# One of four dense blocks gets its gates by adding transfers, and the query work ahead of it is reordered

## The chip, the cores and the metric

The kernel runs on one core of a Trainium2 chip. The metric is device time in microseconds (us) of one execution, as the median of several runs. A profiled execution also gives a span (first to last instruction) and a trace of every engine.

## The reference

One layer of a hybrid block on 1024 tokens of width 1024, all in float32: two token mixers (an SSD and an HGRN2) with a common projection, an output projection, and a feed-forward part that picks experts by product keys. Only the last matters here:

```
q = (xt @ w_query).reshape(t, 8, 2, 128)                      # 8 heads, two halves
s = einsum('thpd,hpnd->thpn', q, sub_keys)                    # 128 keys per half
s_top, i_top = top_k(s, 16)
cand = s_top[:, :, 0, :, None] + s_top[:, :, 1, None, :]      # 16 x 16 sums
c_top, c_idx = top_k(cand.reshape(t, 8, 256), 16)
expert = idx1 * 128 + idx2                                    # one of 16384
gate = softmax(c_top)
hid = gelu(einsum('td,thkd->thk', xt, u_table[expert])) * gate
out = einsum('thk,thkd->td', hid, v_table[expert])
```

Each token has 8 x 16 = 128 chosen experts with a gate each.

## The kernel before

Tokens are handled in eight blocks of 128. The program is a row of stages, each a function with one instruction stream per engine and a barrier at its end: the input norm and `ssd`, then `hgrn`, then `mix_out` (the output projection, the norm, and the choice of experts for blocks 0 to 3), then `peer`.

**The dense half.** Blocks 0 to 3 are computed against all 16384 experts: `peer` walks all of `u_cols` and `v_rows` and multiplies the activations by a dense gate matrix `sel` in DRAM, laid out as [batch of 64 tokens, first key, second key, token], which is zero except for the 128 gates of each token. Blocks 4 to 7 are the gathered half: their rows come by indirect DMA from `u_rows` and `v_rows`, issued by GpSimd (POOL).

**How `sel` is made.** `peer` begins with a loop over `M_GROUPS` = 128 groups of four tokens. For a group VectorE (DVE) writes two one-hot tiles (`hot`, L1806 and L1810: first key compared with a row of counts, and second key compared and multiplied by the gate), TensorE (PE) multiplies them for each token (L1612), ScalarE (ACT) copies the product into one of four staging tiles (L1688, L1691). SP stores a staging tile when a batch of 64 tokens is full, 16 stores of 2 MB. One staging tile is the buffer of the gathered rows, so the gathers begin when its last store has landed; then the main loop of 512 slots runs to the end. Before the loop over the groups, PE turns blocks 4 and 5 (`turn_x`, L1586, copied out by ACT at L1670), then the chosen experts and gates of dense blocks (`turn_picks`, L1594). At groups 4 and 6 PE runs the query and the score of step 16 (`DS`), the first of the gathered half; DVE chooses experts from them after groups 24 and 72.

**The order in `mix_out`.** A loop over the eight blocks `b`, written out by hand for every engine. `HEADS_IN` says which routing steps a block holds: none for blocks 0 and 1, three for each of blocks 2 to 6, and step 15 for block 7. Step `i` is head `i % 8` of dense blocks 0 and 1 (`i` < 8) or 2 and 3, and has two units, one for each block of 128 tokens. PE runs `multiply` (the projection, L1204), `turn_x` and `turn_y` (transposes), `query(i)` (L1215) and `score(i)` (L1226). ACT copies queries and scores out (`query_out`, L1276, `score_out`, L1281) and takes the exponentials (`gates`, L1285). DVE adds the projection to the residual (L1374) and then runs `route` for each unit: L1021 to L1070, and the gates of the unit before at L1075 and L1076. SP loads the weights of a step (`wk_of`, two buffers, queries and keys in one transfer) and the residual `x`, in one queue. POOL scales the mixer's output once (L1335) and then has nothing to do until `peer`.

**`hgrn`** begins with ACT copying the first head's pieces (L786), which starts a chain of ACT and DVE work that PE waits for, while SP loads the next head's weights (L726).

## Time and profile before

| | us |
|---|---|
| median of 3 runs (3871.81 to 3885.21) | 3879.66 |
| profiled execution | 3892.64 |
| its span | 3890.9 |
| PE busy, x12044 | 3551.9 (91%) |
| DVE busy, x6934 | 2925.1 (75%) |
| ACT busy | 1016.8 (26%) |
| POOL busy, x1102 | 1211.6 (31%) |

The profiled execution took 1.7 us more than its span. A row of the timeline gives the start, the duration, the engine, the line and the tiles; in square brackets stand the idle time of that engine just before it and what ended it. Of the page, the DMA line reads 3 or less of ten until slice 19 of 40 and 9 from there on: the first half of the program moves little data, the main loop of `peer` moves nearly all of it.

### The profile page before, as it was taken

The numbers are of one execution on the slowest core, as the hardware profiler recorded it, in microseconds if no ns is written. First come the engines' busy times: TensorE is split into PE (matmuls) and PEld (weight loads), VectorE is DVE, ScalarE is ACT, GpSimd is POOL, SyncE is SP. The second block draws the span as 40 slices with busy tenths as digits, with TensorE's granted clock in tenths as the row PEclk, the third lists the DMA queues.
The fourth block names the chain that finished last, engine by engine and source line by source line (L and its number), as shares of the span: only waits on it lengthen the run. The fifth ranks groups of instructions, "written<-read, shape, count | busy, mean of one in ns | idle before, by whom it ended". The sixth has DMA issues, their size and how long they took to land.

```text
span 3890.9 us, 40738 instructions
## 1 busy us (share of the span) xinstructions
PE 3551.9 (91%) x12044; PEld 2052.8 (53%) x12044; DVE 2925.1 (75%) x6934; ACT 1016.8 (26%) x2525; POOL 1211.6 (31%) x1102
## 2 busy tenths in 40 slices
PE   7999979999969898666899999999999999999997
PEld 4666757777764556455444444434444444444433
DVE  2466757777760788899588878887889888888887
ACT  3333334444441212233111111111221111111111
POOL 1000000000000000000365555555556555555554
PEclk9999989999969999899999999999999999999999
DMA  3101000110012112033999999999999999999997
GB/s 104 33 28 33 1 22 22 32 32 22 22 45 88 67 60 72 30 160 144 354 353 344 377 373 371 332 356 360 374 360 371 368 375 366 356 349 386 358 362 267
DMA packets 294371, 829.61 MB, mean 213 GB/s; under 512 B 22449, under 2 KB 130097, under 8 KB 283953
## 3 DMA queue, kind: packets, MB, share of 16 engines
q0 software_dynamic: 147456, 536.94, 36.9%
q1 hardware_dynamic: 77008, 236.36, 16.0%
q10 hardware_dynamic: 69728, 54.27, 4.3%
q8 instruction: 71, 1.16, 0.1%
q14 instruction: 108, 0.88, 0.1%
HBM read 789.73 MB, written 37.75 MB: 213 GB/s over the span
## 4 chain that ended last, share of the span: by engine, by line
PE 41%; DMA 10%; DVE 5%; issue 2%; ACT 0%; SPq 0%; DVEq 0%; POOLq 0%
PE peer_ps_o L1645 22%; PE peer_ps_d L1631 14%; DMA route_ut<-in_u_cols 5%; DMA peer_mt<-sel 3%; PE peer_ps_q L1566 3%; PE peer_ps_o L1612 2%; DVE peer_mt L1810 2%; DVE peer_mt L1806 1%; DMA peer_ur<-in_u_rows,peer_index 1%; DVE Y L1846 1%; DVE peer_ur L1835 0%; DMA sel<-peer_ur 0%; DVE route_hit L1068 0%; DVE peer_chosen L1070 0%; PE peer_ps_s L1575 0%
## 5 line engine op out<-in xcount | busy, mean ns | idle before, releaser
L1534 POOL DMA_INDIRECT peer_ur<-in_u_rows,peer_index x512 | 594.2, 1160 | 1368.5 <-DMA sel<-peer_ur 694.3
L1631 PE MATMUL peer_ps_d<-hnT,route_ut 128*128 128x512 f32 x2048 | 909.5, 601 | 61.0 <-DMA route_ut<-in_u_cols 60.1
L1631 PEld LDWEIGHTS peer_ps_d<-hnT,route_ut 128*128 128x128 f32 x2048 | 387.2, 192 | 563.9 <-issue 451.5
L1846 DVE SCALAR_TENSOR_TENSOR Y<-peer_vr,peer_hid,Y 128x1024 f32<-128x1024 f32 x512 | 657.5, 1284 | 9.3 <-DMA peer_vr<-in_v_rows,peer_index 9.2
L1835 DVE SCALAR_TENSOR_TENSOR peer_ur<-peer_ur,Y 128x1024 f32<-128x1024 f32 x512 | 626.6, 1224 | 30.8 <-DMA peer_ur<-in_u_rows,peer_index 30.8
L1541 POOL DMA_INDIRECT peer_vr<-in_v_rows,peer_index x512 | 557.4, 1089 | 166.0 <-issue 155.1
L1645 PE MATMUL peer_ps_o<-hnT,Y 128*128 128x512 f32 x1024 | 468.5, 599 | 33.8 <-DVE Y L1822 25.9
L1645 PE MATMUL peer_ps_o<-peer_va,Y 128*128 128x512 f32 x1024 | 467.3, 600 | 0.0
L1645 PEld LDWEIGHTS peer_ps_o<-hnT,Y 128*128 128x128 f32 x1024 | 194.5, 191 | 283.3 <-issue 250.9
L1645 PEld LDWEIGHTS peer_ps_o<-peer_va,Y 128*128 128x128 f32 x1024 | 197.7, 193 | 250.0 <-issue 249.5
L1822 DVE TENSOR_TENSOR Y<-Y,peer_mt 128x512 f32<-128x512 f32 x128 | 88.8, 694 | 290.4 <-ACT Y L1699 161.8
L1699 ACT ACTIVATE Y<-peer_ps_d 128x512 f32<-128x512 f32 x128 | 76.4, 597 | 726.8 <-PE peer_ps_d L1631 691.0
L1706 ACT ACTIVATE peer_act_out<-peer_dots 128x2 f32<-128x2 f32 x256 | 51.2, 200 | 773.0 <-DVE peer_ur L1835 696.3
L375 PE MATMUL ssd_ps_piece<-hnT,w_group 128*128 128x512 f32 x512 | 228.3, 599 | 6.9 <-ACT ssd_raw L459 5.1
L1204 PE MATMUL mo_ps_h<-mo_w,mo_yT 128*128 128x512 f32 x512 | 223.9, 595 | 1.1 <-DVE Y L1374 1.1
L1612 PE MATMUL peer_ps_o<-peer_mt 128*128 128x128 f32 x1024 | 149.7, 292 | 78.2 <-issue 77.0
L1331 POOL IOTA mo_count_u<- 128x128 uint32 x1 | 0.2, 235 | 641.4 <-POOLq L655 641.4
L744 PE MATMUL hg_ps_piece<-hnT,hg_w 128*128 128x512 f32 x448 | 199.2, 598 | 0.0
L748 PE MATMUL hg_ps_piece<-hg_w,hnT 128*128 128x256 f32 x896 | 198.0, 379 | 0.0
L1612 PEld LDWEIGHTS peer_ps_o<-peer_mt 128*128 128x128 f32 x1024 | 129.7, 199 | 98.5 <-issue 98.4
L748 PEld LDWEIGHTS hg_ps_piece<-hg_w,hnT 128*128 128x128 f32 x896 | 168.1, 190 | 21.7
L357 POOL TENSOR_TENSOR ssd_awide<-ssd_a,ones 128x512 f32<-128x512 f32 x32 | 33.8, 1055 | 451.4 <-PE ssd_ps_rows L420 402.6
(262 smaller groups left out, 4712.8 us busy)
## 6 DMA issues: line engine op xcount, KB each, us to landing
route_ut<-in_u_cols SPq DMA_DIRECT2D x128, 512.0 KB
peer_va<-in_v_rows SPq DMA_DIRECT2D x16, 2048.0 KB
hnT<-in_v_rows SPq DMA_DIRECT2D x16, 2048.0 KB
peer_mt<-sel ACTq DMA_DIRECT2D x64, 512.0 KB
route_wk<-in_w_route ACTq DMA_DIRECT2D x14, 1152.0 KB
route_wk<-in_w_route SPq DMA_DIRECT2D x10, 1152.0 KB
hnT<-in_w_route SPq DMA_DIRECT2D x8, 1152.0 KB, 5.1
w_group<-in_w_ssd SPq DMA_DIRECT2D x16, 512.0 KB, 4.1
```

The costliest lines, as they stand in the source:

```text
L375: mm = nc.tensor.matmul(bank, w[:, k, i * P:(i + 1) * P], hnT[:, half, k, :], start=(k == 0), stop=(k == KT - 1))
L744: mm = nc.tensor.matmul(bank, w[:, kt, p * P:(p + 1) * P], hnT[:, half, kt, :], start=(kt == 0), stop=(kt == KT - 1))
L748: mm = nc.tensor.matmul(bank[:, 0:2 * P], hnT[:, half, kt, cols(p - 2)], w[:, kt, 2 * P:4 * P], start=(kt == 0), stop=(kt == KT - 1))
L1204: mm = nc.tensor.matmul(ps_h[:, half, :], yT[:, k, :], w[:, k, half * 512:(half + 1) * 512], start=(k == 0), stop=(k == MT - 1))
L1534: pool.indirect_dma_start(ur[:, r % RING, :], None, u_rows, bass.IndirectOffsetOnAxis(ap=index[:, r // TOPK % 4, r % TOPK:r % TOPK + 1], a ...
L1541: pool.indirect_dma_start(vr[:, r % RING, :], None, v_rows, bass.IndirectOffsetOnAxis(ap=index[:, r // TOPK % 4, r % TOPK:r % TOPK + 1], a ...
L1566: mm = nc.tensor.matmul(ps_q[:, p, :], wq[:, k, p * P:(p + 1) * P], xg[:, k, :], start=(k == 0), stop=(k == KT - 1))
L1612: mm = nc.tensor.matmul(ps_o[:, j % 2, q * P:(q + 1) * P], hot_a[j % 2][:, q, :], hot_b[j % 2][:, q, :], start=True, stop=True)
L1631: mm = nc.tensor.matmul(ps_d[:, e % 2, :], ut[:, e % 2, k, :], xT[:, k, :], start=(k == 0), stop=(k == KT - 1))
L1645: mm = nc.tensor.matmul(ps_o[:, o % OB, :], ht(e, tb), v_tile(e, half), start=(j == 0), stop=(j == GE - 1))
L1835: nc.vector.scalar_tensor_tensor(out=ur[:, s, :], in0=ur[:, s, :], scalar=1.0, in1=Y[:, b, D:MIX], op0=ALU.mult, op1=ALU.mult, accum_out=d ...
L1846: nc.vector.scalar_tensor_tensor(out=hb, in0=vr[:, s, :], scalar=hid[:, c:c + 1], in1=hb, op0=ALU.mult, op1=ALU.add).then_inc(comb_done, 1)
```

## The change

Dense block 0 (2 of the 8 batches of `sel`) is no longer built by one-hot products. `sel` for it is set to zero early in `hgrn` by two transfers that ACT issues from a zero tile that POOL fills. In `mix_out`, once the experts and the gates of a head of block 0 are known, POOL issues 16 indirect transfers that each add one gate per token to `sel` (128 pieces of 4 bytes each); a head waits for the transfers of the head before it. DVE works out the place in `sel` for them. The loop over groups in `peer` has 96 groups for the other three dense blocks.

In `mix_out` the weights of a step come in two transfers, queries and keys, each as soon as its buffer is free, and `x` is loaded in another place of the queue; the first score of a block goes ahead of its second query; for blocks 2 and 3 the second `turn_x` goes behind the second half of the projection; and the turns of blocks 4 and 5 and the query and score of step 16 move from `peer` to the end of `mix_out`, ACT's copies ahead of the last gates.

```diff
+MB = DB - 1
 # hgrn
+        @block.gpsimd
+        def _(pool):
+            nc.gpsimd.memset(zero[:], 0.0).then_inc(zero_ready, 1)
+            pool.wait_ge(sel_zeroed, 16 * (P // SELB))
...
+            act.wait_ge(zero_ready, 1)
+            for batch in range(P // SELB):
+                act.dma_start(sel[batch].rearrange("a i t -> a (i t)").rearrange("a (r c) -> a r c", c=512),
+                              zero[:].unsqueeze(1).to_broadcast([P, KEYS * SELB // 512, 512])).then_inc(sel_zeroed, 16)
             for p in range(HG_PIECES):
                 first_out(0, p)
 # mix_out, SP
-                for i in HEADS_IN[b - 1] if b else []:
-                    if i + 2 < DS:
-                        sp.wait_ge(R.scores_made, i + 1)
-                        sp.dma_start(wk_of[i % 2], w_route[(i + 2) % PH]).then_inc(R.wk_in[i % 2], 16)
+            def load_queries(i):
+                need(sp, R.q_made, i - 1)
+                sp.dma_start(wk_of[i % 2][:, 0:WQ], w_route[i % PH, :, 0:WQ]).then_inc(R.wq_in[i % 2], 16)
+
+            def load_keys(i):
+                need(sp, R.scores_made, i - 1)
+                sp.dma_start(wk_of[i % 2][:, WQ:WK], w_route[i % PH, :, WQ:WK]).then_inc(R.keys_in[i % 2], 16)
...
+            for b in range(NB):
+                now, late = HEADS_IN[b], late_head(b - 1)
+                if late is not None and late + 2 <= DS:
+                    load_keys(late + 2)
+                if now and now[0] + 2 <= DS:
+                    load_queries(now[0] + 2)
+                if b + 1 < NB:
+                    load_x(b + 1)
...
 # mix_out, PE
-                if 1 <= b <= DB:
+                if 1 <= b <= 2:
                     turn_x(b - 1, 1)
                 if now:
                     query(now[0])
                 multiply(b, LATE).then_inc(product, 1)
+                if 3 <= b <= DB:
+                    turn_x(b - 1, 1)
                 if b + 1 < NB:
                     turn_y(b + 1, LATE)
-                if len(now) == 3:
-                    query(now[1])
                 if now:
                     score(now[0])
                 if len(now) == 3:
+                    query(now[1])
                     query(now[2])
                     score(now[1])
+            for b in range(DB, DB + 2):
+                turn_x(b, 0)
+                turn_x(b, 1)
+            query(DS)
+            score(DS)
 # mix_out, ACT
+            for b in range(DB, DB + 2):
+                x_copy(b, 0)
+                x_copy(b, 1)
+            query_out(DS)
             gates(DU - 1)
+            score_out(DS)
 # mix_out, POOL
+            pool.wait_ge(sel_zeroed, 16 * (P // SELB))
+            for h in range(PH):
+                pool.wait_ge(R.routed, 2 * h + 1)
+                pool.wait_ge(R.gated, 2 * h + 1)
+                need(pool, R.scattered, 16 * TOPK * h)
+                for k in range(TOPK):
+                    pool.indirect_dma_start(sel.rearrange("q a i (t o) -> (q a i t) o", o=1),
+                                            bass.IndirectOffsetOnAxis(ap=sel_index[:, h, k:k + 1], axis=0),
+                                            R.picks[D_GATE][:, h * TOPK + k:h * TOPK + k + 1], None,
+                                            compute_op=ALU.add).then_inc(R.scattered, 16)
+            pool.wait_ge(R.scattered, 16 * TOPK * PH)
 # mix_out, DVE
-                route_experts(nc, dve, own, R, n, R.picks[D_CHOSEN][:, pick_place(n)]).then_inc(R.routed, 1)
+                if unit_block(n) < DB - MB:
+                    own.now(route_experts(nc, dve, own, R, n, chosen[:]))
+                    nc.vector.tensor_scalar(sel_index[:, unit_head(n), :], chosen[:], float(SELB), base[:],
+                                            ALU.mult, ALU.add).then_inc(R.routed, 1)
+                else:
+                    route_experts(nc, dve, own, R, n, R.picks[D_CHOSEN][:, pick_place(n)]).then_inc(R.routed, 1)
 # peer
-        M_GROUPS = DB * P // 4
+        M_GROUPS = MB * P // 4
-        HALVES = 2 * DB * P // SELB
+        HALVES = 2 * MB * P // SELB
-        LATE_PICKS = {40: 2, 72: 3}
-        QUERY_AT, ROUTE_AT = 4, (24, 72)
+        LATE_PICKS = {40: 2}
+        ROUTE_AT = (24, 60)
...
-            for r in range(4):
-                turn_x(r)
             turn_picks(0)
             turn_picks(1)
             for j in range(M_GROUPS):
                 if j in LATE_PICKS:
                     turn_picks(LATE_PICKS[j])
-                if j == QUERY_AT:
-                    query(DS)
-                if j == QUERY_AT + 2:
-                    score(DS)
```

In PE's order behind the projection of block 2 (`mo_ps_h` with `mo_yT`), before the change (`mo_ps_q` is a query, `mo_ps_s` a score, `mo_ps_x` a turn of the block before, `mo_ps_y` a turn of the next block):

```order
L1204 MATMUL mo_ps_h<-mo_w,mo_yT 128x512 x16
L1186 MATMUL mo_ps_y<-ident,Y 128x128 x8
L1215 MATMUL mo_ps_q<-hnT,route_wk 128x256 x16
L1226 MATMUL mo_ps_s<-hnT,route_qs 128x128 x4
L1215 MATMUL mo_ps_q<-hnT 128x256 x16
L1226 MATMUL mo_ps_s<-route_wk,route_qs 128x128 x4
```

The same place on PE in the changed kernel:

```order
L1245 MATMUL mo_ps_h<-mo_w,mo_yT 128x512 x16
L1227 MATMUL mo_ps_y<-ident,Y 128x128 x8
L1268 MATMUL mo_ps_s<-hnT,route_qs 128x128 x4
L1257 MATMUL mo_ps_q<-hnT,route_wk 128x256 x16
L1257 MATMUL mo_ps_q<-hnT 128x256 x16
L1268 MATMUL mo_ps_s<-route_wk,route_qs 128x128 x4
```

The first score of the block now stands ahead of the second query. The order shows x16 and x4 where the trace counts x32 and x8.

At the end of `mix_out` and the start of `peer` (the two branches lie between them), PE before the change:

```order
L1204 MATMUL mo_ps_h<-mo_w,mo_yT 128x512 x16
L1226 MATMUL mo_ps_s<-route_wk,route_qs 128x128 x4
L1103 UNCONDITIONAL_BRANCH
L1558 UNCONDITIONAL_BRANCH
L1586 MATMUL peer_ps_t<-ident,Y 128x128 x16
L1594 MATMUL peer_ps_t<-ident,route_ut 128x128 x6
L1612 MATMUL peer_ps_o<-peer_mt 128x128 x16
L1566 MATMUL peer_ps_q<-peer_xg,route_wk 128x256 x16
```

and in the changed kernel:

```order
L1245 MATMUL mo_ps_h<-mo_w,mo_yT 128x512 x16
L1268 MATMUL mo_ps_s<-route_wk,route_qs 128x128 x4
L1236 MATMUL mo_ps_x<-ident,Y 128x128 x16
L1257 MATMUL mo_ps_q<-route_xg,hnT 128x256 x16
L1268 MATMUL mo_ps_s<-hnT,route_qs 128x128 x4
L1118 UNCONDITIONAL_BRANCH
L1633 UNCONDITIONAL_BRANCH
L1668 MATMUL peer_ps_t<-ident,route_ut 128x128 x6
L1680 MATMUL peer_ps_o<-peer_mt 128x128 x160
```

The sixteen turns, the query and the score of step 16 moved ahead of the barrier; behind it the turns of the picks and the groups follow at once.

On POOL, from `hgrn` to the barrier behind `mix_out`, in the changed kernel (`hg_zero` is the zero tile):

```order
L740 MEMSET hg_zero 128x512
L657 UNCONDITIONAL_BRANCH
L1385 UNCONDITIONAL_BRANCH
L1387 IOTA mo_count_u 128x128
L1388 IOTA mo_base_u 128x1
L1392 TENSOR_TENSOR Y<-Y,osq 128x1024 x8
L1401 DMA sel<-route_ut,mo_sel_index 8388608x1 x128
L1118 UNCONDITIONAL_BRANCH
```

The memset, the second count and the 128 transfers are new on POOL.

## Rows read from the trace of the kernel before

**Rows 1.** Windows: PE, PEld, DVE, ACT, POOL busy (count), PE clock, DMA share, GB/s.

```profile
1268.00:1611.50 343.50, 282.00 (x1017) 187.23 (x1015) 287.77 (x1244) 74.73 (x202) 0.00 (x0) 0.91 0.16 56
1611.50:1858.30 246.80, 164.27 (x1093) 141.01 (x1093) 227.95 (x721) 90.44 (x270) 0.00 (x0) 0.93 0.32 132
1870.70:3872.00 2001.30, 1911.04 (x4680) 881.30 (x4680) 1637.43 (x2967) 352.11 (x1059) 1151.57 (x1024) 0.98 0.97 361
```

**Rows 2.** Timeline of DVE in the loop over groups of `peer`.

```profile
1636.86 0.69 DVE L1806 TENSOR_TENSOR peer_mt<-route_count,peer_pickedT 128x512 f32<-128x512 f32 x1 [5.88 <-PE peer_ps_o L1612]
...
1638.50 0.69 DVE L1806 TENSOR_TENSOR peer_mt<-route_count,peer_pickedT 128x512 f32<-128x512 f32 x1
...
1643.38 0.68 DVE L1806 TENSOR_TENSOR peer_mt<-route_count,peer_pickedT 128x512 f32<-128x512 f32 x1
...
1676.58 0.17 DVE L1798 CAST peer_index<-peer_chosen 128x16 uint32<-128x16 f32 x1
```

**Rows 3.** Waits, 1226 to 1600: who waited for what, us in total, times, longest.

```profile
DVE route_ti L1021 <- ACT route_sc L1281: 31.0, 6, 7.3
PE mo_ps_q L1215 <- DMA hnT<-in_w_route: 15.4, 3, 5.2
PE mo_ps_q L1215 <- DMA route_wk<-in_w_route: 10.3, 2, 5.2
```

**Rows 4.** Timeline of `mix_out`, DVE's waits and the query ahead of a score.

```profile
1268.85 7.07 PE L1215 MATMUL mo_ps_q<-hnT,route_wk 128*128 128x256 f32 x32
...
1277.48 0.49 DVE L1021 MAX8 route_ti<-route_sc 128x8 f32<-128x128 f32 x2 [7.35 <-ACT route_sc L1281]
...
1334.88 1.23 DVE L1374 TENSOR_TENSOR Y<-mo_ps_h,hnT 128x1024 f32<-128x1024 f32 x1 [2.18 <-PE mo_ps_h L1204]
...
1402.48 1.23 DVE L1374 TENSOR_TENSOR Y<-mo_ps_h,hnT 128x1024 f32<-128x1024 f32 x1 [2.83 <-PE mo_ps_h L1204]
...
1591.41 0.49 DVE L1021 MAX8 route_ti<-route_sc 128x8 f32<-128x128 f32 x2 [1.70 <-ACT route_sc L1281]
```

**Rows 5.** Timeline, end of `mix_out` and start of `peer`; the first row stands for a cold query.

```profile
1281.92 10.06 PE L1215 MATMUL mo_ps_q<-hnT 128*128 128x256 f32 x32 [5.11 <-DMA hnT<-in_w_route]
...
1600.82 1.28 ACT L1285 ACT_TABLE_LOAD   x1
...
1611.06 0.23 DVE L1076 TENSOR_SCALAR route_ut<-route_gx,route_gsum 128x16 f32<-128x16 f32 x1
...
1611.61 1.09 PE L1586 MATMUL peer_ps_t<-ident,Y 128*128 128x128 f32 x4 [28.50 <-PEq L1103]
...
1612.54 0.69 DVE L1868 SCALAR_TENSOR_TENSOR route_ut<-route_ut 128x512 f32<-128x512 f32 x1
...
1618.88 0.87 PE L1594 MATMUL peer_ps_t<-ident,route_ut 128*128 128x128 f32 x3 [0.78 <-ACT peer_xg L1670]
```

**Rows 6.** Timeline, start of `hgrn`, and later rows of the kinds that it gains.

```profile
533.88 0.63 ACT L786 ACTIVATE hg_raw_q<-Y 128x512 f32<-128x512 f32 x1 [4.51 <-PEq L262]
...
535.77 2.87 SPq L726 DMA_DIRECT2D hg_w<-in_w_hg  x3
...
555.85 3.22 PE L763 MATMUL hg_ps_att<-hg_W 128*128 128x64 f32 x14 [25.14 <-DVE hg_qs L916]
...
1870.52 1.06 ACTq L1718 DMA_DIRECT2D peer_mt<-sel  x2
```

**Rows 7.** DMA issues by line: queue, count, KB each, us to landing.

```profile
sel<-peer_ur SPq DMA_DIRECT2D x4, 2048.0 KB, 12.0
```

**Rows 8.** Gathers: the line (ns min/median/max, first and last start), and timeline rows.

```profile
L1534 POOL DMA_INDIRECT peer_ur<-in_u_rows,peer_index x512: 932/1236/1965, 1870.7 to 3853.6; - x171
...
1872.17 0.94 POOL L1534 DMA_INDIRECT peer_ur<-in_u_rows,peer_index  x1 [0.30 <-issue]
...
1882.48 1.22 DVE L1835 SCALAR_TENSOR_TENSOR peer_ur<-peer_ur,Y 128x1024 f32<-128x1024 f32 x1 [26.25 <-DMA peer_ur<-in_u_rows,peer_index]
```

**Rows 9.** The first of 32 gate writes in `mix_out`, timeline of DVE.

```profile
1289.82 0.23 DVE L1076 TENSOR_SCALAR route_ut<-route_gx,route_gsum 128x16 f32<-128x16 f32 x1
```

More of the change, by code:

```diff
@@ L645, in _, with hgrn @@
             groups(dve, body)
-def hgrn(nc, w_hg, lb_logits, C, hnT, Y, osq, ysq):
+def hgrn(nc, w_hg, lb_logits, C, hnT, Y, osq, ysq, sel, sel_zeroed):
     with ExitStack() as ctx:
@@ L1095, in now, with mix_out @@
         self.hold()
-def mix_out(nc, x, w_out, mix_w, ffn_w, w_route, C, Y, osq, ysq, xnT, R):
+def mix_out(nc, x, w_out, mix_w, ffn_w, w_route, sel, sel_zeroed, C, Y, osq, ysq, xnT, R):
     with ExitStack() as ctx:
@@ L1164, in _, with load_x @@
                 sp.dma_start(w[:, ks, :], w_out[:, ks, :]).then_inc(w_in[g], 16)
-            for i in range(2):
-                sp.dma_start(wk_of[i], w_route[i]).then_inc(R.wk_in[i], 16)
-            for b in range(NB):
+            def load_queries(i):
[4 more added lines that the diff above has]
+                sp.dma_start(wk_of[i % 2][:, WQ:WK], w_route[i % PH, :, WQ:WK]).then_inc(R.keys_in[i % 2], 16)
+            def load_x(b):
                 sp.wait_ge(h_ready, past(b))
                 sp.dma_start(xr, xd[:, b, :]).then_inc(x_in, 16)
-                for i in HEADS_IN[b - 1] if b else []:
-                    if i + 2 < DS:
-                        sp.wait_ge(R.scores_made, i + 1)
-                        sp.dma_start(wk_of[i % 2], w_route[(i + 2) % PH]).then_inc(R.wk_in[i % 2], 16)
+            for i in range(2):
+                load_queries(i)
+                load_keys(i)
+            load_x(0)
+            for b in range(NB):
[6 more added lines that the diff above has]
+                    load_x(b + 1)
+                if now and now[0] + 2 <= DS:
+                    load_keys(now[0] + 2)
+                if len(now) == 3:
+                    load_queries(now[1] + 2)
+                    if now[2] + 2 <= DS:
+                        load_queries(now[2] + 2)
+                    load_keys(now[1] + 2)
         @block.tensor
@@ L1270, in x_copy @@
                 act.wait_ge(x_turned, 2 * b + part + 1)
-                nc.scalar.activation(xnT[:, 0, part * 4:(part + 1) * 4, cols(b)], ps_x[:], ACT.Copy).then_inc(x_out, 1)
+                to = xnT[:, 0, :, cols(b)] if b < DB else R.xg[:, :, cols(b - DB)]
+                nc.scalar.activation(to[:, part * 4:(part + 1) * 4, :], ps_x[:], ACT.Copy).then_inc(x_out, 1)
             def query_out(i):
@@ L1369, in _ @@
             own.now(nc.vector.tensor_copy(R.count[:], count_u[:]))
+            own.now(nc.vector.tensor_copy(base[:], base_u[:]))
+            own.now(nc.vector.tensor_scalar(base[SELB:P, :], base[SELB:P, :], float(KEYS * KEYS * SELB - SELB), None,
+                                            ALU.add))
             for b in range(NB):
@@ L1738, in store @@
                 act.dma_start(od[:, b, :], Y[:, b, D:MIX]).then_inc(written, 16)
-            for r in range(4):
-                x_copy(r)
             pick_copy(0)
@@ L1864, in norm @@
                                                op0=ALU.mult, op1=ALU.mult).then_inc(f_normed, 1)
-            own.now(nc.vector.tensor_scalar(first_key[:], picks[D_CHOSEN], 1.0 / KEYS, 0.5 / KEYS - 0.5, ALU.mult, ALU.add))
-            own.now(nc.vector.tensor_copy(picks[D_FIRST], first_key[:]))
-            nc.vector.scalar_tensor_tensor(out=picks[D_SECOND], in0=picks[D_FIRST], scalar=-float(KEYS),
-                                           in1=picks[D_CHOSEN], op0=ALU.mult, op1=ALU.add).then_inc(split_done, 1)
+            rest = slice((DB - MB) * P, DB * P)
+            own.now(nc.vector.tensor_scalar(first_key[:], picks[D_CHOSEN][:, rest], 1.0 / KEYS, 0.5 / KEYS - 0.5,
+                                            ALU.mult, ALU.add))
+            own.now(nc.vector.tensor_copy(picks[D_FIRST][:, rest], first_key[:]))
+            nc.vector.scalar_tensor_tensor(out=picks[D_SECOND][:, rest], in0=picks[D_FIRST][:, rest], scalar=-float(KEYS),
+                                           in1=picks[D_CHOSEN][:, rest], op0=ALU.mult, op1=ALU.add
+                                           ).then_inc(split_done, 1)
             for j in range(M_GROUPS):
```

91 lines of the change are left out of this document (49 added, 42 removed).

## The prediction

> **What bounds the kernel now.** I read the windows by stage first [rows 1]: the main loop of `peer` takes 2001.3 us with the DMA engines 0.97 busy at 361 GB/s. The change moves no byte into or out of that loop; it starts when the last staging tile has been stored, whenever that is, so what is won or lost ahead of it shifts it as a whole. The two stages in question lie ahead: `mix_out` from its third block on (343.5 us, PE busy 282.0 and DVE 287.8, DMA share 0.16, POOL idle) and the start of `peer` (246.8 us, DVE busy 228.0, PE 164.3). Next the timeline of the loop over groups [rows 2]: DVE starts a group every (1643.38 - 1638.50) / 3 = 1.627 us with no idle time in its rows, so a group costs what DVE takes for its five instructions. In `mix_out` DVE also sets the pace, but it waits: six times for the score of a block's first step, 31.0 us in all [rows 3], and twice for the projection, 2.18 and 2.83 us [rows 4].
>
> **The change part by part, in us.**
>
> *Groups.* 32 of 128 groups go: 32 x 1.627 = 52.1. The routing behind two of the groups stays. Nothing else is near the bound there (DMA share 0.32), so I take it whole. The store of the last staging tile, and the gathers behind it, come as they did.
>
> *Query and score of step 16 leave the loop.* The query stands between two groups on PE and DVE waits 5.88 for it [rows 2]. That goes: 5.9. The score's part is too small to count.
>
> *Turns leave the start of `peer`.* The first turn starts at 1611.61 and the picks are turned at 1618.88 [rows 5], so four turns with their copies take 1.82 each. Without them the picks wait only for DVE's split, which ends at 1612.54 + 0.69 = 1613.2, and for 384 columns in place of 512 about 0.4 sooner. So the first group starts 1618.9 - 1612.9 = 6.0 earlier.
>
> *The order in `mix_out`.* Before, the second query (7.07) runs on PE ahead of the first score, and DVE waits 7.35 [rows 4]. Now the score runs at once, and what is left is ACT: it squares the new residual and then copies the score. Block 7 has only one query and already shows that case: a wait of 1.70 [rows 4]. I take 1.70 for all six blocks: 31.0 - 6 x 1.70 = 20.8. DVE then reaches the residual add later or earlier with PE? PE has 282.0 of work in the 343.5 [rows 1]; of its idle time 28.5 lie at the end [rows 5] and 25.7 are five waits for weights [rows 3], which the earlier loads take away (queries are now asked for one whole score and one `x` load sooner). So PE can finish the last projection near 1611.5 - 28.5 - 25.7 = 1557, and DVE will want it at about 1588 - 24 = 1564. The two waits for the projection (5.0) should go as well. Against that stand 8 units with one more dependent DVE instruction; the nearest row is the cast of 0.17 behind the same reduction in `peer` [rows 2], so I put 0.2 each, 1.6. Sum: 20.8 + 5.0 - 1.6 = 24.2 won. Bounds: nothing, if PE takes over (a rival), and 28 if ACT's part lies beside DVE's scaling of another block.
>
> *The tail of `mix_out`.* The new turns, the query and the score come after PE's last score, in 28.5 us in which PE is idle, but they don't run there: ACT's copies of the turns stand behind the root of block 7, which ends at 1600.8 [rows 5], and the turns wait for the copies. From there: first copy 0.6, three more turns 3 x 1.82 = 5.5, the query, then on ACT the copy of it, a table load of 1.28 [rows 5] and the exponentials, and only then DVE's last gates; these last four together 2.8. For the query I take 10.06, the row that follows an idle stretch [rows 5], since PE does little from its last score on; at 7.07 it would be 3.0 less, at twice 7.07 4.1 more. 1600.8 + 0.6 + 5.5 + 10.1 + 2.8 = 1619.8, where DVE's last gates ended at 1611.06 + 0.23 = 1611.3 [rows 5]: 8.5 lost, between 5.5 and 12.6. What is late next is only `peer` as a whole, since all engines meet at the barrier.
>
> *Zeroing.* ACT now waits for a memset of 512 columns on POOL and issues two transfers ahead of its first copy in `hgrn`; issuing two took 1.06 on ACT [rows 6]. ACT and DVE work in a chain from 533.88 until PE's first product at 555.85, which had waited 25.14 [rows 6], so this delay is paid: 1.3, between 0.5 and 2.5. The 8.4 MB of zeros travel beside the weights of the next head (three loads issued from 535.77 [rows 6]); a store of 2 MB took up to 12.0 [rows 7], so the zeros take up to 48. PE wants the first weights behind its rows at 555.85; sharing evenly, the 2 MB of weights with 2 MB of zeros would be in after 24 at the most, at about 560. I count nothing, and 25 as a rival.
>
> *The adding transfers.* The trace has none, and no scatter either; the nearest row is the gather of `peer`, also 128 pieces by POOL: 0.94 with 0.30 to the next [rows 8], so 1.24 each. The first gather starts at 1870.7 and DVE has its data at 1882.48 [rows 8], so at most 11.8 to landing, on busy DMA engines. A head is then 16 x 1.24 + 11.8 = 31.6, eight heads 253. They can begin with the first gates, 1289.8 [rows 9] less 5.65 of wait, with 1.5 added by the terms above: 1285.7, and end near 1539. `mix_out` ends at 1611.5 + 1.3 - 24.2 + 8.5 = 1597.1. POOL has nothing else there. So they cost nothing, under a cover of (1597.1 - 1285.7) / 8 = 38.9 for a head. From the lower side nothing could be cheaper than free; the upper side is the first rival.
>
> **Sum.** 52.1 + 5.9 + 6.0 + 24.2 - 8.5 - 1.3 = 78.4 won. The profiled execution took 3892.6, so it would take 3814.2; it lies 13.0 above the median of the runs shown (3879.7), so the median should come to 3801.
>
> **Rivals.**
>
> *The adds are slow and `mix_out` waits for them (slower).* POOL's last wait holds the barrier. With 11.8 for the last landing of a head, the cover of 38.9 is used up at (38.9 - 11.8) / 16 = 1.69 for each transfer, and the whole gain at (38.9 + 78.4 / 8 - 11.8) / 16 = 2.31. An add has to read and to write its place; if that makes it twice the slowest gather, 2 x 1.965 [rows 8] = 3.93, a head takes 74.7, POOL ends at 1883, 286 late, and the time is 3801 + 286 = 4087. For it: 4-byte pieces, in a form that the trace doesn't have. Against it: POOL has to work out 128 places per transfer as for a gather, and 16 transfers of a head may overlap. The Trainium skill (DMA: Bandwidth & Descriptors, Specifications) says that below 512 B the DMA engine reads, changes and writes, which speaks for this rival; the same page (Two DMAs through the same engine are not ordered) reports that such packets, directly one behind the other, read before the earlier one has written, so that they overlap, which speaks against it. No run here shows either.
>
> *POOL is held up by DVE.* The gathers reach 1.965 beside a busy DVE [rows 8]. If every transfer took that, with 0.30 between, a head would take 48.1, POOL would end at 1670, 73 late, and 3874 would be no change. Against it: the median is 1.236 with DVE busy 1637 of 2001 [rows 1], as dense as in `mix_out`. The Trainium skill (DMA: Bandwidth & Descriptors, SWDGE vs HWDGE vs iDMA) has such a rule: DVE in its two-port modes locks GpSimd out of the memory where it writes its descriptors. By that rule this rival's time holds; the trace's median bears it out only a little.
>
> *The reordering wins nothing.* The wait only moves, because PE is as loaded as DVE (282.0 against 287.8) and ACT works in order behind DVE's units. Then the 25.8 are not won: 3827. Against it: the 25.7 of weight waits.
>
> *The zeros stand ahead of the weights.* If the DMA engines served them first, the weights would come 25 late: 3826.
>
> **How the numbers follow.** The forecast has 0.73, with 3801 and its own range 3786 to 3818 (tail and `mix_out` bounds, and the 7 that the runs scatter to a side). The reordering for nothing 0.07, the zeros 0.05, both still faster; small sizes off in other ways, still faster, 0.03. POOL held up 0.04, no change. Slow adds 0.08, slower. 0.3% is 11.6 us, about what a measurement of this kernel can tell from no change. Faster 0.88, same 0.04, slower 0.08. The range reaches over the two middle rivals to 3838 and down to 3784; it leaves out the slow adds, the held-up POOL and some for the sizes.
>
> **What the profile would show.** Right: 96 x 4 instances at `hot`'s second line, 1.63 per group, no query between; in `mix_out` DVE waits of 1 to 2 for the score and none for the projection; 128 transfers on POOL at about 1.2 that end long before the barrier; a PE gap at the end of `mix_out`, then turns, a query and DVE's last gates behind them; PE's first product in `hgrn` 1 to 2 later. Wrong: POOL's transfers reaching up to the barrier, PE waiting for weights at the start of `hgrn`, or a slower main loop.

## The result, and the profile after

| | before | after |
|---|---|---|
| median of 6 runs | 3878.3 (3871.1 to 3887.6) | 3841.7 (3828.4 to 3852.7) |
| profiled execution | 3892.6 | 3848.4 |

Faster by about 1%: ratio 0.9905, 95% interval 0.989 to 0.992. That is 36.6 us, where 78.4 were forecast; 3841.7 lies 3.7 above the upper end of the range (3784 to 3838). Medians, here and in the table of the experiments, are of executions at a granted clock of 0.955 to 0.970 of full speed; three slow ones at 0.554 to 0.813 (4403.7 to 6266.2 us) are left out.

The windows by stage of the kernel after, in the columns of [rows 1]: `mix_out` from its third block, the start of `peer`, the main loop from the first gather to the last product.

```profile
1271.50:1604.00 332.50, 286.69 (x1074) 189.80 (x1073) 295.12 (x1255) 77.30 (x208) 211.57 (x128) 0.92 0.32 59
1604.00:1785.00 181.00, 115.82 (x778) 99.84 (x778) 174.35 (x558) 65.39 (x199) 0.00 (x0) 0.92 0.30 126
1797.40:3827.50 2030.10, 1924.65 (x4680) 885.06 (x4680) 1637.54 (x2966) 352.77 (x1059) 1154.70 (x1024) 0.98 0.96 356
```

The loop starts 73.3 us sooner (1797.4 against 1870.7), close to the forecast. But it now takes 2030.1 instead of the 2001.3 of [rows 1]: 28.8 are lost again inside a loop that should only have been shifted. (73.3 - 28.8 = 44.5 is the difference of the two profiled executions; the one before lay 14.3 above its median, the one after 6.7, so between typical executions the loop lost about 36: an estimate from these numbers.)

Who waited for whom in the loop, us in total, times, longest; first before, then after.

```profile
DVE Y L1822 <- DMA peer_mt<-sel: 117.1, 29, 8.4
PE peer_ps_d L1631 <- DMA route_ut<-in_u_cols: 60.1, 43, 8.0
PE peer_ps_o L1645 <- DVE Y L1822: 25.9, 7, 6.9
```

```profile
DVE Y L1884 <- DMA peer_mt<-sel: 135.1, 29, 8.9
PE peer_ps_d L1699 <- DMA route_ut<-in_u_cols: 51.7, 40, 6.4
PE peer_ps_o L1713 <- DVE Y L1884: 51.3, 13, 7.2
```

The loop has 16 groups of eight experts. At the end of a group PE forms the output product (`peer_ps_o`), which needs DVE's multiplication of the activations by the picked gates from `sel` for each expert; ACT loads these for two experts at a time (`peer_mt<-sel`). The third line of each view is PE's wait for that: in 7 groups before, in 13 after. The timeline of one group after:

```profile
1968.62 0.35 ACTq L1831 DMA_DIRECT2D route_wk<-in_w_route  x1
1969.01 0.45 ACTq L1832 DMA_DIRECT2D route_wk<-in_w_route  x1
...
1976.00 0.38 ACTq L1785 DMA_DIRECT2D peer_mt<-sel  x1
...
1998.06 0.69 DVE L1884 TENSOR_TENSOR Y<-Y,peer_mt 128x512 f32<-128x512 f32 x1 [7.14 <-DMA peer_mt<-sel]
...
2007.06 0.68 DVE L1884 TENSOR_TENSOR Y<-Y,peer_mt 128x512 f32<-128x512 f32 x1
...
2007.80 2.08 PE L1713 MATMUL peer_ps_o<-hnT,Y 128*128 128x512 f32 x2 [3.26 <-DVE Y L1884]
```

The gates for experts 6 and 7 are asked for at 1976.00 and used at 1998.06, 22.1 later; DVE waits 7.14, does expert 6, then expert 7 at 2007.06, and PE waits 3.26 in the middle of its product. Just ahead of that load stand, on the same queue, the weights of the next routing step: before, one transfer of 1152 KB; after, 1024 KB (L1831) and 128 KB (L1832). This edit is part of the change, though the section on the change names it for `mix_out` only, and the prediction did not cost it.

### The profile page after: what moved, and what is told of

It reads as the page before. It is cut to its first block, busy times and chain, and to the rows that moved or that the text cites. A ratio compares the mean times of both kernels' runs of the same rounds, so it can differ in the third digit from the quotient of the medians.

```text
span 3846.7 us, 40107 instructions
## 1 busy us (share of the span) xinstructions
PE 3519.2 (91%) x11785; PEld 2016.6 (52%) x11785; DVE 2879.8 (75%) x6784; ACT 995.0 (26%) x2460; POOL 1427.0 (37%) x1232
## 4 chain that ended last, share of the span: by engine, by line
PE 38%; DMA 11%; DVE 6%; issue 2%; ACT 0%; POOL 0%; DVEq 0%; SPq 0%; ACTq 0%; POOLq 0%
PE peer_ps_o L1713 21%; PE peer_ps_d L1699 13%; DMA peer_mt<-sel 8%; DMA route_ut<-in_u_cols 3%; PE peer_ps_q L1641 3%; DVE peer_mt L1872 1%; PE peer_ps_o L1680 1%; DVE Y L1908 1%; DVE peer_mt L1868 1%; DVE peer_ur L1897 1%; DVE route_hit L1083 0%; DVE peer_chosen L1085 0%; DVE route_hit L1081 0%; PE peer_ps_s L1651 0%; DMA sel<-peer_ur 0%
## 5 line engine op out<-in xcount | busy, mean ns | idle before, releaser
L1897 DVE SCALAR_TENSOR_TENSOR peer_ur<-peer_ur,Y 128x1024 f32<-128x1024 f32 x512 | 626.7, 1224 | 30.8 <-DMA peer_ur<-in_u_rows,peer_index 30.8
L1401 POOL DMA_INDIRECT sel<-route_ut,mo_sel_index x128 | 211.6, 1653 | 169.7 <-DVE route_ut L1091 109.3
L757 PEld LDWEIGHTS hg_ps_piece<-hg_w,hnT 128*128 128x128 f32 x896 | 168.1, 190 | 21.7
L1680 PE MATMUL peer_ps_o<-peer_mt 128*128 128x128 f32 x768 | 114.1, 295 | 63.8 <-issue 62.7
```

The lines of the kernel that those rows point to most:

```text
L757: mm = nc.tensor.matmul(bank[:, 0:2 * P], hnT[:, half, kt, cols(p - 2)], w[:, kt, 2 * P:4 * P], start=(kt == 0), stop=(kt == KT - 1))
L1401: pool.indirect_dma_start(sel.rearrange("q a i (t o) -> (q a i t) o", o=1), bass.IndirectOffsetOnAxis(ap=sel_index[:, h, k:k + 1], axis=0) ...
L1680: mm = nc.tensor.matmul(ps_o[:, j % 2, q * P:(q + 1) * P], hot_a[j % 2][:, q, :], hot_b[j % 2][:, q, :], start=True, stop=True)
L1897: nc.vector.scalar_tensor_tensor(out=ur[:, s, :], in0=ur[:, s, :], scalar=1.0, in1=Y[:, b, D:MIX], op0=ALU.mult, op1=ALU.mult, accum_out=d ...
```

## The experiments

"Sel load" in the table is that 22.1: from the issue of the load for experts 6 and 7 to DVE's multiplication of expert 6, mean over the groups in which DVE waited for it (their number in brackets). Since that number differs, here is the same mean over all 16 groups: 20.3 before, 21.9 after, 19.6 in e1_one_load, 24.0 in e10_four_pieces, 16.3 in e4_late_load, 16.4 in e12_split_late; the order of these kernels stays the same. Loop is from the first gather to the last product, as above. The kernel before, run beside them, had medians of 3875.9 to 3879.5. Cuts in the code are marked by three dots.

| kernel | median us | ratio to before, interval | loop us | sel load us (groups) |
|---|---|---|---|---|
| before | 3878.3 | | 2001.3 | 20.4 (15) |
| after | 3841.7 | 0.9905 (0.989 to 0.992) | 2030.1 | 22.8 (12) |
| e1_one_load | 3800.7 | 0.9796 (0.978 to 0.981) | 1984.9 | 19.6 (16) |
| e2_before_split | 3902.4 | 1.0056 (1.004 to 1.007) | 2012.1 | 22.0 (13) |
| e3_no_adds | 3877.8 | 0.999 (0.998 to 1.000) | 2021.9 | 21.7 (15) |
| e4_late_load | 3749.6 | 0.9664 (0.965 to 0.968) | 1931.7 | 17.3 (9) |
| e5_halves | 3844.1 | 0.9908 (0.989 to 0.993) | 2029.4 | 22.5 (14) |
| e6_keys_late | 3803.4 | 0.9808 (0.979 to 0.982) | 1989.3 | 20.3 (14) |
| e7_before_late | 3820.6 | 0.9859 (0.984 to 0.988) | 1926.8 | 16.6 (7) |
| e8_best | 3745.5 | 0.9661 (0.965 to 0.968) | 1932.5 | 17.6 (5) |
| e10_four_pieces | 3885.5 | 1.0023 (1.001 to 1.004) | 2065.2 | 25.3 (14) |
| e11_sync_queue | 3799.1 | 0.9799 (0.978 to 0.982) | 1982.1 | 18.1 (5) |
| e12_split_late | 3747.8 | 0.9664 (0.965 to 0.968) | 1930.9 | 17.5 (6) |

### Is it the split of the load?

**e1_one_load**

```diff
-                    act.dma_start(wk[:, 0:WQ], w_route[(n // 2 + 1) % PH, :, 0:WQ]).then_inc(R.wq_in[1], 16)
-                    act.dma_start(wk[:, WQ:WK], w_route[(n // 2 + 1) % PH, :, WQ:WK]).then_inc(R.keys_in[1], 16)
+                    act.dma_start(wk[:], w_route[(n // 2 + 1) % PH]).then_inc(R.wq_in[1], 16)
...
```

The one load that SP issues ahead of the loop is put together in the same way.

> The changed kernel with the weights of a routing step fetched in the last loop (and just ahead of it) in one transfer of 1152 KB again, as in the kernel before; all else as changed. In the changed kernel the stretch from the first gather to the loop's end takes 2030 us (before: 2001), and the product of a group of eight experts waits for the picked gates' load 13 times (before: 7). Theory A, the split: the second piece of the weights, in rows of 1 KB on ScalarE's queue ahead of that load, holds it up; then the loop is 2001 us again and the time about 3842 - 29 = 3813 us. Theory B, the phase: how the groups fall is settled by the state in which the loop starts and by nothing in its code; then the time stays near 3842 us, or moves without going back to 2001 us.

3800.7: theory A, 41.0 below the changed kernel, and where the prediction had put the change. In the profiled executions the loop is 45.2 shorter, and it starts 4.2 sooner; that start is scatter, since kernels that are the same up to there start it between 1793.2 and 1798.2. Its window and waits in the loop:

```profile
1793.20:3778.10 1984.90, 1906.22 (x4680) 880.48 (x4680) 1636.13 (x2966) 351.65 (x1059) 1148.13 (x1024) 0.99 0.97 364
```

```profile
DVE Y L1881 <- DMA peer_mt<-sel: 117.1, 31, 8.7
PE peer_ps_d L1697 <- DMA route_ut<-in_u_cols: 58.3, 44, 6.4
PE peer_ps_o L1711 <- DVE Y L1881: 20.4, 6, 6.9
```

PE's waits for the gates are back at 20.4 in 6 groups. Its own busy time falls too, 1924.65 to 1906.22 for the same 4680 products, at a granted clock of 0.99 for 0.98. Windows of the group shown above, after, up to the end of PE's wait and behind it, in the columns of [rows 1]:

```profile
2000.00:2007.80 7.80, 4.54 (x12) 1.72 (x10) 7.66 (x12) 0.68 (x3) 5.16 (x4) 1.00 0.93 302
2007.80:2009.90 2.10, 2.10 (x3) 1.07 (x4) 2.10 (x3) 0.00 (x0) 0.24 (x1) 0.50 0.91 337
```

Up to the wait of 3.26 the granted clock is 1.00 (2.4 GHz), behind it 0.50 (1.2 GHz): the two products there took 2.08, and two behind a wait of 0.81 in e4_late_load took 1.12. So a wait can cost more than its length.

**e2_before_split**: the same two lines put into the kernel before.

> The kernel before with one edit: the 14 weight loads of the last loop in two transfers (1024 KB and 128 KB), as the changed kernel has them. Theory A (the split holds up the picked gates' load): the loop grows from 2001 to about 2030 us and the time from 3878 to about 3907 us, with 13 groups instead of 7 waiting for that load. Theory B (phase): within 5 us of 3878 us.

3902.4, 22.9 above the kernel before that was run beside it (3879.5); 22.0 instead of 20.4 for the sel load, and PE waits in 11 groups instead of 7. Theory A in direction, but little over half of the 41.0 that the same edit is worth in the changed kernel; why it costs less here is open. Theory B (the phase) is not needed: the edit alone makes the loop longer, with the start of the kernel before.

**e3_no_adds**

```diff
-MB = DB - 1
+MB = DB
...
-            for h in range(PH):
-                pool.wait_ge(R.routed, 2 * h + 1)
...
-                                            compute_op=ALU.add).then_inc(R.scattered, 16)
...
-                act.dma_start(sel[batch].rearrange("a i t -> a (i t)").rearrange("a (r c) -> a r c", c=512),
-                              zero[:].unsqueeze(1).to_broadcast([P, KEYS * SELB // 512, 512])).then_inc(sel_zeroed, 16)
```

> The changed kernel with all four dense blocks built by one-hot products (128 groups instead of 96), no adding transfers and no zeroing; loads, scores and queries stay reordered, the loop's weight loads stay in two pieces. Ahead of the loop the adds are worth 32 groups of 1.627 us = 52.1 us and cost about 4 us of zeroing, so the loop starts some 48 us later than in the changed kernel. If the loop's 29 us come with the reordered part (theory A, or the places of the tiles in memory): loop 2030 us, time about 3842 + 48 = 3890 us, slower than before. If they come with the adds (the block of the picked gates written by them is read more slowly, or the loop's start state): loop 2001 us, time about 3861 us.

3877.8, between the two. The loop, 2021.9, is long without any add, so the adds are not what makes it so. It starts at 1837.1: the reordered part alone wins 33.6 ahead of the loop and, by the medians (3877.8 against 3879.5), gives nearly all of it back in it; the adds with the zeroing win the other 39.7 (to 1797.4).

### What of the load costs

**e5_halves**

```diff
-                    act.dma_start(wk[:, 0:WQ], w_route[(n // 2 + 1) % PH, :, 0:WQ]).then_inc(R.wq_in[1], 16)
-                    act.dma_start(wk[:, WQ:WK], w_route[(n // 2 + 1) % PH, :, WQ:WK]).then_inc(R.keys_in[1], 16)
+                    act.dma_start(wk[:, 0:WK // 2], w_route[(n // 2 + 1) % PH, :, 0:WK // 2]).then_inc(R.wq_in[1], 16)
+                    act.dma_start(wk[:, WK // 2:WK], w_route[(n // 2 + 1) % PH, :, WK // 2:WK]).then_inc(R.keys_in[1], 16)
```

> The changed kernel with the loop's weight load still in two transfers, but cut in the middle: two of 576 KB with rows of 4.5 KB, in place of 1024 KB with rows of 8 KB and 128 KB with rows of 1 KB. The changed kernel took 3841.7 us with the picked gates for experts 6 and 7 of a group 22.8 us from issue to use, e1_one_load 3800.7 us with 19.6 us. Theory A1, short rows: what costs is the piece of 1 KB rows; then this is e1_one_load's time, 3801 us, and 19.6 us. Theory A2, the number of transfers: each transfer that stands in the queue costs by itself, whatever its rows; then 3842 us and 22.8 us.

3844.1 and 22.5: theory A2. Short rows have no part in it that shows; two halves cost what 8:1 costs.

**e6_keys_late**: the second `dma_start` under `if n + 1 < UNITS and n % 2 == 1 and sl == 1`.

> The changed kernel with the keys' 128 KB fetched six slots after the queries' 1024 KB, behind the last load of picked gates of the group; the queries' piece stays ahead of the load for experts 6 and 7. If it is the second transfer in front of that load that costs (A1 and A2 both), the time falls to e1_one_load's 3801 us, or some us below it since 1024 instead of 1152 KB stand in front; the load then takes 19 to 20 us. If the cost is in the queries' piece having other rows (8 KB instead of 9 KB), it stays at 3842 us and 22.8 us.

3803.4 and 20.3: nearly all of the cost is the second transfer in front of the gates, not the first one's shape.

**e10_four_pieces**, against e1_one_load:

```diff
-                    act.dma_start(wk[:], w_route[(n // 2 + 1) % PH]).then_inc(R.wq_in[1], 16)
+                    for c in range(4):
+                        act.dma_start(wk[:, c * WK // 4:(c + 1) * WK // 4],
+                                      w_route[(n // 2 + 1) % PH, :, c * WK // 4:(c + 1) * WK // 4]).then_inc(R.wq_in[1], 16)
```

> e1_one_load with the loop's weight load in four transfers of 288 KB (rows of 2.25 KB), at the same slot. From one transfer to two the time rose by 41 us and the use of the picked gates for experts 6 and 7 went from 19.6 to 22.8 us behind their issue. If each further transfer in the queue ahead of them costs as much (theory A2), two more add 82 us to the changed kernel: about 3924 us, and some 29 us from issue to use. If only the first cut costs, 3842 us.

3885.5 and 25.3: it goes on rising, 43.7 for two more transfers where the first extra one cost 41.0. Neither number was expected; the sel load rose by 3.2 for the first and by 2.5 for the next two together. The wait that grew:

```profile
PE peer_ps_o L1711 <- DVE Y L1883: 109.5, 19, 11.0
```

In the loops' DMA queue rows (packets, MB, share), ACT's queue after, in e1_one_load and in e10_four_pieces:

```profile
q10 hardware_dynamic: 70880, 51.12, 7.9%
```

```profile
q10 hardware_dynamic: 68864, 51.12, 8.1%
```

```profile
q10 hardware_dynamic: 74912, 51.13, 7.9%
```

The bytes are the same. Each cut adds 144 packets to each of the 14 loads: 70880 - 68864 = 2016 = 14 x 144, and 74912 - 68864 = 6048 = 14 x 3 x 144. By the same count a load of the gates (rows of 512 B) is itself (68864 - 14 x 144 - 2 x 144) / 64 = 1040 packets, the last term being two stores of the output in that window; 17.3 us for 1040 make 2.4 for 144. That is an estimate, near the 2.3 by which one load of weights ahead holds the gates up (e4_late_load, below) and near the first cut's 3.2, but above the 2.5 of the next two cuts together (288 packets, 4.8).

The Trainium skill (DMA: Bandwidth & Descriptors, Queues, rings and completion order) says that a DMA engine goes round the queues that have work for it, one packet of each in turn, a packet being several descriptors as a rule. By that rule more packets ahead of the gates mean more turns of the gathers' queue to sit through; the runs agree as far as e5_halves goes, where other sizes in the same number gave the same time, but no row shows that the packets counted here, 128 for the rows and 16 more, are the Trainium skill's packets.

Since each cut here added a transfer and 144 packets at once, which of the two counts is open.

### Where the load stands

**e4_late_load**, against e1_one_load:

```diff
-                if n + 2 < UNITS and n % 2 == 0 and sl == 3:
+                if n + 1 < UNITS and n % 2 == 1 and sl == 1:
```

> As e1_one_load, and that one transfer issued six slots later in each group of sixteen slots: behind the last load of picked gates of the group instead of between two of them. If what makes a group's product wait is the 1152 KB that stand in the queue ahead of the picked gates' load (the mechanism on which theory A rests), PE's 51 us of waits there go and the loop falls below the 2001 us of the kernel before, by up to 26 us more (the waits that the kernel before had): time 3787 to 3813 us. If the load is late for another reason (the gathers hold the 16 engines), the time is that of e1_one_load within 5 us; if the weights then come too late for the next query, a new wait of PE for them shows and the time is longer.

3749.6, better than the lower bound expected. The loop's window and waits:

```profile
1797.10:3728.80 1931.70, 1891.23 (x4680) 876.01 (x4680) 1636.01 (x2966) 353.39 (x1059) 1156.58 (x1024) 0.99 0.99 374
```

```profile
DVE Y L1881 <- DMA peer_mt<-sel: 68.6, 24, 9.1
PE peer_ps_d L1697 <- DMA route_ut<-in_u_cols: 24.3, 22, 6.3
PE peer_ps_o L1711 <- DVE Y L1881: 13.6, 4, 6.9
```

Even one transfer of weights in front held the gates up by 2.3 (19.6 against 17.3). Moved behind them it also frees `u_cols`: PE's waits for it fall from 58.3 to 24.3. That and PE's busy time, 15.0 less, are the larger part of the 51.1 won over e1_one_load; PE's waits for the gates fall by 6.8 only. Why `u_cols` comes sooner no run separates. The DMA engines' share rises to 0.99, 374 GB/s.

**e7_before_late**: the same edit in the kernel before.

> The kernel before with one edit: the loop's weight load, one transfer of 1152 KB, issued behind the last load of picked gates of each group, as in e4_late_load. There it was worth 51 us against e1_one_load. If the wait for the picked gates stands in the loop as such, whatever ran ahead of it, it is worth the same here: 3882 - 51 = 3831 us, with the load for experts 6 and 7 at 17 us (20.4 in the kernel before). If e4_late_load's gain needs the changed start of the loop (theory B), clearly less: 3855 us or more.

3820.6, 55.3 below the kernel before: what the place of the load costs stood in the loop as such, whatever ran ahead of it.

**e12_split_late**: the changed kernel with both pieces moved there.

> The changed kernel with its two transfers of weights (1024 and 128 KB), both issued behind the last load of picked gates of the group, as e4_late_load does with one. If a further transfer costs only because it stands ahead of the picked gates, two are as good as one there: 3750 us within 6 us. If a further transfer costs by itself wherever it stands, up to 41 us more: 3790 us.

3747.8: two transfers are as good as one where nothing urgent stands behind them. So here a cut costs by its place.

**e11_sync_queue**, against e1_one_load, with ACT's load taken out:

```diff
...
+                    n = DU + 2 * g + 2
+                    if e == g * GE + 5 and n + 2 < UNITS:
+                        sp.wait_ge(R.scores_made, n // 2 + 1)
+                        sp.dma_start(wk[:], w_route[(n // 2 + 1) % PH]).then_inc(R.wq_in[1], 16)
```

> e1_one_load with the loop's weight load issued by SyncE, on the queue that brings the u_cols tiles, at about the same time (behind the tile of expert 5 of the group). If what delays the picked gates is what stands ahead of them in their own queue, they now come some 17 us after issue, as in e4_late_load, and the u_cols tiles of experts 6 and 7 come late in their place: PE's waits for them grow, and the time lies between e4_late_load's 3750 us and e1_one_load's 3801 us or above. If it is the load on the 16 engines, whichever queue it comes from, the picked gates stay at 19 to 20 us and the time near 3801 us.

3799.1, as e1_one_load, but by neither way expected: the gates for experts 6 and 7 do come in time (18.1, and only 5 groups wait), and `u_cols` isn't late for it either (PE waits 25.3 for it, against 58.3). Late is now the load before, for experts 4 and 5: 21.3 in the mean (12 groups), against 17.3 (13 groups) in e1_one_load, and PE's waits for the gates rise from 20.4 to 45.5. Its waits, and one group of its timeline:

```profile
DVE Y L1882 <- DMA peer_mt<-sel: 106.2, 19, 8.7
PE peer_ps_o L1715 <- DVE Y L1882: 45.5, 14, 6.9
```

```profile
2082.42 0.37 ACTq L1787 DMA_DIRECT2D peer_mt<-sel  x1
2088.84 0.43 SPq L1604 DMA_DIRECT2D route_wk<-in_w_route  x1
...
2103.81 0.69 DVE L1882 TENSOR_TENSOR Y<-Y,peer_mt 128x512 f32<-128x512 f32 x1 [7.24 <-DMA peer_mt<-sel]
```

In one queue the load ahead of the weights is spared (17.0 to 17.7 in every kernel with the weights on ACT's queue) and the one behind pays; from another queue the weights slow the load that is already under way. The Trainium skill (DMA: Bandwidth & Descriptors, Issuing engines are not separate DMA queues) says that transfers of all issuers share the same 16 engines and interleave; this run agrees.

### The other terms of the sum

**e9_index_only** (one execution, 3806.9): e1_one_load without the loop `for h in range(PH)` of adds on POOL.

> e1_one_load without the 128 adding transfers; the zeroing, the 96 groups and VectorE's index instructions (8 of 331 ns with one more dependent step) stay, so the gates of the first dense block are left out of the result. In e1_one_load and the changed kernel mix_out's blocks are 59.6 us apart at the last residual adds, in e3_no_adds (neither adds nor index instructions) 58.4 us. Theory K, the instructions: the 1.2 us of a block are the index instructions on VectorE, which sets the pace; then it stays at 59.6 here. Theory L, contention: VectorE's small instructions take longer while GpSimd issues transfers (the cast 222 ns in the mean against 182 without adds, the scaling of 16 indices 240 against 175); then it falls, to about 58.4 + 0.6 = 59.0 us if the index instructions cost 0.4 us each for 1.6 of them in a block, and the cast is back at about 182 ns.

The residual adds in `mix_out` (first and last start), after, in e3_no_adds and here:

```profile
L1451 DVE TENSOR_TENSOR Y<-mo_ps_h,hnT x8: 1215/1216/1225, 1199.2 to 1571.4; 128x1024 f32<-128x1024 f32 x8
```

```profile
L1435 DVE TENSOR_TENSOR Y<-mo_ps_h,hnT x8: 1214/1215/1226, 1192.8 to 1558.5; 128x1024 f32<-128x1024 f32 x8
```

```profile
L1441 DVE TENSOR_TENSOR Y<-mo_ps_h,hnT x8: 1214/1215/1226, 1198.1 to 1566.0; 128x1024 f32<-128x1024 f32 x8
```

They span 372.2, 365.7 and 367.9 us. So of 6.5 that the adds cost `mix_out`, 2.2 are the index instructions, and 4.3 (3.1 against e1_one_load's 371.0) go with the adds: theory L, with a share for K. These are single executions, and the span differs by 2.0 among nine kernels with the same `mix_out` up to there (370.2 to 372.2), so the shares are rough. Groups of DVE in `mix_out`, after and in e9_index_only (busy, mean ns):

```profile
L1050 DVE TENSOR_SCALAR route_ti<-route_ti 128x16 f32<-128x16 f32 x30 | 7.2, 240 | 1.0
L1049 DVE CAST route_ti<-route_ix 128x32 f32<-128x32 uint32 x30 | 6.7, 222 | 1.0
L1429 DVE TENSOR_SCALAR mo_sel_index<-mo_chosen,mo_base 128x16 uint32<-128x16 f32 x8 | 2.6, 331 | 0.3
```

```profile
L1049 DVE CAST route_ti<-route_ix 128x32 f32<-128x32 uint32 x31 | 5.6, 181 | 1.1
L1050 DVE TENSOR_SCALAR route_ti<-route_ti 128x16 f32<-128x16 f32 x31 | 5.4, 175 | 1.1
L1419 DVE TENSOR_SCALAR mo_sel_index<-mo_chosen,mo_base 128x16 uint32<-128x16 f32 x8 | 1.9, 235 | 0.3
```

DVE's casts and scalings last longer while POOL issues adds: 30 x 41, 30 x 65 and 8 x 96 ns make 3.9 us, the size of the share that goes with the adds. The Trainium skill (Advanced Engine Details and Errata, Mode Summary) says that DVE's second port to SBUF is shared with GpSimd, and that two-port instructions and GpSimd block each other; the rows agree that the two hold each other up, but which mode these instructions ran in no row shows.

**e8_best**, against e4_late_load:

```diff
-            act.wait_ge(zero_ready, 1)
-            for batch in range(P // SELB):
...
             for p in range(HG_PIECES):
                 first_out(0, p)
...
             for part in (1, 2):
                 prepare(0, 0, part)
+            act.wait_ge(zero_ready, 1)
+            for batch in range(P // SELB):
...
-            query_out(DS)
             gates(DU - 1)
+            query_out(DS)
             score_out(DS)
```

> e4_late_load with two more edits: the zeroing transfers are issued on ScalarE's queue behind the last of the first preparations of the stage before mix_out instead of ahead of them, and at the end of mix_out the last gates of the dense half go on ScalarE ahead of the copy of query 31 (VectorE waited 7 to 8 us there). The first should give back the 3 to 6 us by which mix_out's first product starts later than in e3_no_adds, the second up to 8 us: 3749.6 - 4 - 8 = about 3738 us. Rival: PE's query 31 or its score ends later by as much, and only the zeroing's 4 us come back: 3746 us.

(The "query 31" of this text is the query of step `DS` = 16.) 3745.5: the rival, with 4.1 won over e4_late_load. The zeroing's cost came back: `mix_out`'s first product starts at 1162.2, against 1166.8 to 1170.2 in the nine other kernels with zeroing, and 1161.6 to 1165.6 in the four without. The tail gave nothing. DVE no longer waits for the exponential, but it then waits for the barrier, since query and score of step 16 hold it:

```profile
1586.00 0.23 DVE L1091 TENSOR_SCALAR route_ut<-route_gx,route_gsum 128x16 f32<-128x16 f32 x1
1594.58 0.36 DVE L1926 TENSOR_SCALAR peer_first_key<-route_ut 128x384 uint32<-128x384 f32 x1 [8.35 <-PEq L1118]
```

This is the fastest kernel here, though its interval meets those of e4_late_load and e12_split_late.

## Why the prediction was right in its sum and wrong in its time

**The step that failed** is the first: "The change moves no byte into or out of that loop; it starts when the last staging tile has been stored, whenever that is, so what is won or lost ahead of it shifts it as a whole." The bytes are indeed the same (51.12 MB on ACT's queue). But 14 loads in the loop became two transfers each, and the prediction costed the split only in `mix_out`. It also read the loop from one window row, a DMA share of 0.97, and not from its waits, which show that the loads for the last experts of a group already came too late in 7 of 16 groups. The cost is 41.0 (after against e1_one_load), 22.9 in the kernel before. With that one edit undone the time is 3800.7, against 3801 forecast. That the two agree to 1 us is partly luck: the terms ahead of the loop come to 70.7 and not to 78.4, as shown below, and the loop of e1_one_load happened to start 4.2 sooner than that of the changed kernel. "A slower main loop" stood under what would show the prediction wrong; no rival carried it.

**Groups, 52.1:** 52.2. From the first one-hot tile to the first gather 244.6 (e3_no_adds) and 192.4 (after).

**Query out of the groups, 5.9, and turns, 6.0:** the former stretch is 250.4 before and 244.6 in e3_no_adds, 5.8. From DVE's last gates to the first one-hot tile it takes 9.0 before and 3.1 there, 5.9.

**Order in `mix_out`, 24.2:** the residual adds span 392.9 before, 372.2 after: 20.7. The reordering alone gives 27.2 (e3_no_adds, without index instructions, for which 1.6 was counted and 2.2 measured). The mechanism is as forecast: DVE's waits for the first score of a block, 31.0 in [rows 3], are now

```profile
DVE route_ti L1036 <- ACT route_sc L1330: 8.7, 6, 2.2
```

and PE's waits for weights and DVE's two waits for the projection (5.0) are gone. What was missed is the 3 to 4 by which DVE slows beside the adds.

**Tail, -8.5:** from the last residual add to DVE's last gates 22.8 before, 30.8 after: 8.0 lost. The size was right; its cause was put on ACT's order (exponentials behind the query's copy), but e8_best shows that the query and the score themselves hold the barrier.

**Zeroing, -1.3:** mis-sized. The start of `hgrn` on ACT, after:

```profile
534.19 5.35 ACTq L854 DMA_DIRECT2D sel<-hg_zero  x2
539.58 0.63 ACT L795 ACTIVATE hg_raw_q<-Y 128x512 f32<-128x512 f32 x1 [10.45 <-issue]
```

ACT stands idle 10.45 ahead of its first copy, in [rows 6] 4.51: 5.9 lost. The price was taken from two loads of 512 KB, 1.06 together, but issuing these two transfers of 4096 KB took 5.35. The rival that the zeros stand ahead of the weights did not come: they landed 21.2 after issue (median; up to 48 was feared), and PE waits for no weights at the start of `hgrn`, only 31.1 for DVE instead of 25.1.

**Adds, 0 on the path:** right, but the numbers behind it were off both ways, and that they made up for each other was luck.

```profile
L1401 POOL DMA_INDIRECT sel<-route_ut,mo_sel_index x128: 1542/1543/2422, 1289.7 to 1559.4; - x128
```

An add takes 1.54 (1.65 in the mean, with 0.35 to the next: 2.0 where 1.24 was forecast), but POOL waits only 16.9 in 6 times, 2.8 each and 4.3 at the most, for a head to land, where 11.8 was the bound. A head is 16 x 2.0 + 2.8 = 34.8, inside the cover of 38.9, and the last add starts at 1559.4, some 40 ahead of the barrier. Slow adds and a held-up POOL did not come; what came was the reverse of the latter, DVE held up by POOL.

**Sum ahead of the loop:** 52.2 + 5.8 + 5.9 + 20.7 - 8.0 - 5.9 = 70.7 by these terms, 73.3 measured, 78.4 forecast. The 2.6 between the first two lie ahead of `mix_out`'s first residual add, which starts 3.6 later after the change (1199.2 against 1195.6) and not 5.9, and in rounding; kernels with the same stages up to there differ by as much. The forecast was too good by 3.5 in the order of `mix_out` and by 4.6 in the zeroing.

## What to carry to other kernels

In this loop, cutting a transfer in two was free only where nothing urgent stood behind it; ask of each queue what is behind the edit in every loop that it reaches, not only in the stage that it is for. With the DMA engines 0.97 busy, the order within a queue is a resource: moving one weight load behind the last urgent load of its group was worth 51 us here, more than the whole change, and 55 us in the kernel before. Before it is said of a loop that it "only shifts", its waits should be read.

## What the runs showed of the hardware

- One load of weights cut into two transfers of the same bytes, ahead of a load of 512 KB on DMA engines 0.97 busy, delayed the use of that load by 3.2 us (2.2 over all groups); cut into four, by 5.7 (4.4).
- Behind a wait of 3.26 us TensorE's granted clock was 0.50 (1.2 GHz), and two products took 2.08 us instead of 1.12.
- Issuing a transfer of 4096 KB from a zero tile read 16 times over by a broadcast took ACT 2.68 us; the 1024 KB piece of weights took 0.35.
- An adding transfer of 128 pieces of 4 bytes took POOL 1.54 us in the median, 1.65 in the mean, where a gather of 128 rows takes 0.93 at the least and 1.24 in the median [rows 8]; POOL waited 2.8 us in the mean, 4.3 at the most, for the last of a head to land.
- While POOL issued them, DVE's cast of 128x32 took 222 ns in the mean instead of 181, its scaling of 128x16 240 instead of 175 (214 and 227 in e1_one_load, which has the same adds).
